# A two-layer hybrid mixer with experts on one core: the mixer's steps in another order, and products that nobody reads beside the norms and the route

## What was changed

The list is written anew, and with it the splits get names of their own. `hi:` and `lo:` steps say where ACT and DVE split a piece; those not named keep their place.

1. `ml_in` is cut into `ml_conv` (the sums) and `ml_in` (the gating); the first split of `gate00` is queued between the two.
2. `ds_topk` does four rounds, the copy of the fox output follows, `ds_topk2` does the other four and the mask.
3. `sum:br1:0`: the first half of `br1`'s gated sums on DVE stands ahead of `rw_tr`. The rwkv bonus product moves ahead of PE's wait for `rw_fm_done`. Of the eight masks the four of rKT come behind the three operations that make XT, and POOL's levels wait for XT.
4. The two lo splits of `gate30` move from ahead of `rw_m1` to behind `rw_m2` and behind `rw_app`.
5. `rw_gn`: gain and bonus are multiplied with the output gate in `rw_state`, so that behind the reciprocal two operations stand instead of five.
6. `keep_busy`: products of 128x128 with 128x256 constants in fp32, whose result nobody reads, on PE ahead of and behind the norms' transposes, behind the router logits, the ranks and the first gather.
7. The first five pairs of the first expert go to the high slots, issued once the branches of layer 1 are summed; the low slots follow.

The diff, cut to its core:

```diff
 SCHEDULE = [
...
-    "z_rw0", "ds_dot0", "part:z_rw1", "ml_D", "ml_in", "z_rw1", "ds_dot1", "part:gate00", "ml_qk", "part:gate00",
-    "fx_L", "part:gate00", "gate00", "ds_topk", "fx_T", "part:gate01", "part:gate01", "fx_O", "ml_T", "gate01", "br0",
+    "z_rw0", "ds_dot0", "part:z_rw1", "ml_D", "ml_conv", "hi:gate00:0", "lo:gate00:0", "ml_in", "z_rw1", "ds_dot1", "part:gate00", "ml_qk", "part:gate00",
+    "fx_L", "part:gate00", "gate00", "ds_topk", "fx_T", "part:gate01", "part:gate01", "fx_O", "ds_topk2", "ml_T", "gate01", "br0",
...
-PAIR_SLOTS = sorted(range(PAIRS_LOW), key=lambda i: LEFT_AT[i]) + list(range(PAIRS_LOW, PAIRS))
+PAIR_SLOTS = list(range(PAIRS_LOW, PAIRS)) + sorted(range(PAIRS_LOW), key=lambda i: LEFT_AT[i])
...
+        sp.wait_ge(sem("merged"), 2 * LAYERS)
...
-            if j < RING_EXPERT and left < FIRST_EXPERT - 1:
+            if j < RING_EXPERT and pair_slot(n) >= PAIRS_LOW:
+                load_pair(None, j, n, None)
+            elif j < RING_EXPERT and left < FIRST_EXPERT - 1:
                 load_pair(None, j, n, left - 1)
...
+        def keep_busy(b, n):
+            for _ in range(n):
+                mm(pb[b][:, 0:256], c_("before"), c_("masks"), start=True, stop=True)
...
                         if b == 0 and kk == 0:
+                            if step == "norm_ffn":
+                                keep_busy(5, 5 if tt == 0 else 2)
+                            else:
+                                keep_busy(3, 6 if tt == 0 else 2)
                             pe.wait_ge(sem("normed"), TT * j + tt + 1)
...
+            keep_busy(5, 3)
...
             ins.then_inc(sem("router_logits"), 1)
+            keep_busy(6, 5)
             pe.wait_ge(sem("took_done"), 1)
...
         route()
+        keep_busy(6, 12)
         pe.wait_ge(sem("main_pick"), 1)
         gather("main_", WIDE[0])
+        keep_busy(6, 2)
...
-            elif s == "ds_topk":
-                for r in range(TOPK // 8):
+            elif s in ("ds_topk", "ds_topk2"):
+                for r in range(TOPK // 16):
...
-                for pre, dst in (("rLT", LQ), ("rKT", KQ)):
+                def masked(pre, dst):
...
+                masked("rLT", LQ)
                 drained(ve, l, "rLT3")
...
                 tt_(XT, XT, c_("ident64")...).then_inc(sem("rw_xt0"), 1)
+                masked("rKT", KQ)
...
+                    if ep == "rS2":
+                        drained(ve, l, "rG")
+                        for blk in range(2):
+                            ts(gain[:, blk, :], gout[:, blk, :], s_(l, "ln_g")[:, blk:blk + 1], ALU.mult)
+                            ins = stt(bon[:, blk, :], bon[:, blk, :], s_(l, "ln_b")[:, blk:blk + 1], gout[:, blk, :], ALU.add, ALU.mult)
...
+                link(tt_(Ys, Yc, gain, ALU.mult))
                 drained(ve, l, "rVar")
                 link(v.reciprocal(lw, lw))
-                link(tt_(Yc, Yc, lw, ALU.mult))
-                for blk in range(2):
-                    ins = ts(Yc[:, blk, :], Yc[:, blk, :], s_(l, "ln_g")..., ALU.mult, s_(l, "ln_b")..., ALU.add)
-                link(ins)
-                link(tt_(Yc, Yc, bon, ALU.add))
-                tt_(yT[:, 1, :, :], Yc, gout, ALU.mult).then_inc(sem("rwkv_out"), 1)
+                link(tt_(Ys, Ys, lw, ALU.mult))
+                tt_(yT[:, 1, :, :], Ys, bon, ALU.add).then_inc(sem("rwkv_out"), 1)
...
-            drained(gp, l, "rLT3")
+            gp.wait_ge(sem("rw_xt0"), l + 1)
```

More of the change, by code:

```diff
@@ L58, with _with_splits @@
     "norm_mix", "z_ml", "z_lat", "z_mvo", "ds_norm", "z_fox", "ds_tr", "ml_gate", "part:z_rw0", "part:z_rw0", "ds_q",
-    "z_rw0", "ds_dot0", "part:z_rw1", "ml_D", "ml_in", "z_rw1", "ds_dot1", "part:gate00", "ml_qk", "part:gate00",
-    "fx_L", "part:gate00", "gate00", "ds_topk", "fx_T", "part:gate01", "part:gate01", "fx_O", "ml_T", "gate01", "br0",
+    "z_rw0", "ds_dot0", "part:z_rw1", "ml_D", "ml_conv", "hi:gate00:0", "lo:gate00:0", "ml_in", "z_rw1", "ds_dot1", "part:gate00", "ml_qk", "part:gate00",
+    "fx_L", "part:gate00", "gate00", "ds_topk", "fx_T", "part:gate01", "part:gate01", "fx_O", "ds_topk2", "ml_T", "gate01", "br0",
     "ml_N", "ds_L", "gate10", "ml_Y", "part:gate11", "part:gate11", "ds_T", "gate11", "ds_O", "part:gate20", "ds_Y",
-    "part:gate20", "rw_mix", "gate20", "rw_lora", "part:gate21", "rw_fm", "part:gate21", "rw_tr", "rw_prod", "gate21",
-    "br1", "rw_x0", "rw_m1", "br2", "rw_m2", "rw_m3", "rw_m4", "rw_m5", "rw_app", "rw_state", "gate30", "rw_Y",
-    "rw_gn", "gate31", "br3", "mrg_tr", "out0", "out1", "norm_ffn",
-]
[3 rows of a table added]
+]
+def _with_splits(steps):
+    groups = [s for s in steps if s in GROUPS or s[:3] == "out"]
+    out, before = [], dict(zip(groups[1:], groups))
+    after = {g: h for h, g in before.items()}
+    for s in steps:
+        if s in after:
+            out += [e for e in (f"hi:{after[s]}:0", f"lo:{after[s]}:0") if e not in steps]
+        out.append(s)
+        if s in after:
+            out += [e for e in (f"hi:{after[s]}:1", f"lo:{after[s]}:1") if e not in steps]
+    return out
+SCHEDULE = _with_splits(SCHEDULE)
 def _episodes():
@@ L909, in rw_tr @@
             branch_half(l, 1)
+            pe.wait_ge(sem("rw_bon_in"), l + 1)
+            begin(pe, l, "rBon")
+            mm(bank("rBon")[:, :], c_("pair_ones"), t0.rearrange("p a b -> p (a b)"), start=True, stop=True)\
+                .then_inc(filled("rBon"), 1)
             pe.wait_ge(sem("rw_fm_done"), l + 1)
@@ L913, in rw_tr @@
             turn("rtK", lambda blk, tt: k2[:, blk, tsl(tt)])
-            begin(pe, l, "rBon")
-            mm(bank("rBon")[:, :], c_("pair_ones"), t0.rearrange("p a b -> p (a b)"), start=True, stop=True)\
-                .then_inc(filled("rBon"), 1)
         def rw_prod(l):
@@ L1547, in _ @@
             for s in SCHEDULE:
-                following = next_split(l, s) if s in SPLIT_GROUPS else None
-                if following is not None:
-                    split_hi(following, FIRST_OF[l, s])
-                step_act(l, s)
-                for group_, at in SPLIT_LATER.items():
-                    if s == at:
-                        split_hi(next_split(l, group_) + 1)
-                if following not in (None, FIRST_DENSE) and s not in SPLIT_LATER:
-                    full(act_e, l, s + "b")
-                    split_hi(following + 1)
+                if s[:3] == "hi:":
+                    _, group_, kk = s.split(":")
+                    earlier = SPLIT_GROUPS[SPLIT_GROUPS.index(group_) - 1]
+                    if kk == "1":
+                        full(act_e, l, earlier + "b")
+                    split_hi(FIRST_OF[l, group_] + int(kk), FIRST_OF[l, earlier] if kk == "0" else None)
+                elif s == "out1" and l == 0:
+                    split_hi(FIRST_DENSE, FIRST_OF[l, s])
+                step_act(l, s)
             if l == 0:
@@ L2060, in _ @@
             for s in SCHEDULE:
[L2061 to L2069 removed]
+                if s[:3] == "lo:":
+                    _, group_, kk = s.split(":")
+                    split_lo(FIRST_OF[l, group_] + int(kk))
+                elif s == "out1" and l == 0:
+                    split_lo(FIRST_DENSE)
+                step_vec(l, s)
             if l == 0:
```

39 lines of the change are left out of this document (13 added, 26 removed), and 3 rows, old and new, of the table SCHEDULE.

## The computation

```
for l in range(2):
    h = rmsnorm(x, norm_mix_g[l])
    z = h @ w_in[l]                       # inputs of four branches, and four gates of width 1024
    y_dsa, y_rwkv, y_mlstm, y_fox = four sequence mixers of z
    merged = sum_n sigmoid(z_gate[n]) * (y_n @ w_branch[l, n])
    x = x + merged @ w_out[l]
    h = rmsnorm(x, norm_ffn_g[l])
    x = x + (swiglu(h, 2816 wide) if l == 0 else moe_swiglu(h, 8 experts, top 2, 3584 wide))
return rmsnorm(x, final_norm_g)
```

## Baseline

| stretch (us from the first instruction) | what | us | PE busy | DVE busy |
|---|---|---|---|---|
| 0 to 12.9 | first loads, first norm | 12.90 | 0.00 | 2.27 |
| 12.9 to 337.85 | mixer of layer 0 | 324.95 | 303.37 | 211.22 |
| 337.85 to 529.2 | dense layer | 191.35 | 187.23 | 95.84 |
| 529.2 to 845.8 | mixer of layer 1 | 316.60 | 295.71 | 204.75 |
| 845.8 to 873.9 | norm and route | 28.10 | 18.47 | 12.57 |
| 873.9 to 990.6 | first expert | 116.70 | 116.70 | 6.14 |
| 990.6 to 1699 | the other seven | 708.40 | 689.97 | 67.69 |
| 1699 to 1711.5 | last norm, store | 12.50 | 1.72 | 5.46 |

### One profiled run, no edit

One profiled execution on the slowest core, in us unless ns is written; L12 is line 12 of the kernel. 1 busy time (PEld: TensorE's weight loads), 2 busy tenths in 40 slices (PEclk: granted clock), 3 DMA queues, 4 the chain that ended last, 5 costly groups with the idle time before them and its releaser, 6 DMA issues.

```text
span 1711.5 us, 34395 instructions
## 1 busy us (share of the span) xinstructions
PE 1613.2 (94%) x15522; PEld 1080.4 (63%) x15522; DVE 605.9 (35%) x1012; ACT 440.6 (26%) x681; POOL 33.1 (2%) x27
## 2 busy tenths in 40 slices
PE   6999989899998999989889999999999999899995
PEld 6977767699987977757655633565335653356431
DVE  3667774645544667684520010100101011010101
ACT  4554523534533554523300010000100001000010
POOL 0000030000000000030000000000000000000000
PEclk9989989999999989999989999999999999999998
DMA  6423412345653423412499999999999999999994
GB/s 267 165 90 135 146 39 102 143 179 195 230 198 139 171 99 123 148 51 99 166 421 383 354 418 428 425 426 424 428 427 425 426 425 428 427 425 426 424 428 194
DMA packets 41106, 472.73 MB, mean 276 GB/s; under 512 B 4544, under 2 KB 4544, under 8 KB 5632
## 3 DMA queue, kind: packets, MB, share of 16 engines
q1 hardware_dynamic: 40592, 468.86, 67.8%
q0 software_dynamic: 368, 1.65, 0.2%
HBM read 469.44 MB, written 1.05 MB: 275 GB/s over the span
## 4 chain that ended last, share of the span: by engine, by line
PE 80%; DVE 9%; DMA 6%; ACT 2%; issue 2%; SPq 0%; DVEq 0%; ACTq 0%
PE bank L592 68%; DMA pairs_high<-stream 5%; DVE arena L1661 3%; PE bank L1192 2%; DVE ring_a_r L1661 2%; PE bank L1247 1%; DVE arena L1667 1%; ACT high_a L1340 1%; DVE xn L1661 1%; PE bank L1206 1%; PE bank L956 1%; PE bank L868 1%; DMA smalls<-small 1%; DVE arena L1664 1%; PE bank L1209 1%
## 5 line engine op out<-in xcount | busy, mean ns | idle before, releaser
L592 PE MATMUL bank<-pairs_high,hsel 128*32 128x256 f32 (+1 forms) x3920 | 310.3, 410 | 2.7 <-DMA pairs_high<-stream 2.7
L592 PEld LDWEIGHTS bank<-pairs_high,hsel 128*32 128x32 f32 (+1 forms) x3920 | 148.4, 114 | 151.3 <-issue 82.9
L1661 DVE TENSOR_TENSOR ring_a_r<-ring_a,high_a 128x2048 fp32r<-128x2048 f32 x82 | 187.2, 2289 | 134.7 <-ACT high_a L1340 134.6
L1661 DVE TENSOR_TENSOR arena<-arena,bank 128x256 f32<-128x256 f32 (+2 forms) x122 | 44.5, 392 | 486.3 <-ACT arena L1594 468.0
L1340 ACT ACTIVATE high_a<-ring_a 128x2048 fp32r<-128x2048 f32 x82 | 156.8, 1913 | 127.8 <-PE bank L592 109.8
L592 PE MATMUL bank<-pairs_low,hsel 128*32 128x256 f32 (+1 forms) x2352 | 186.3, 410 | 0.4 <-DVE hsel L1661 0.4
L1594 ACT ACTIVATE arena<-bank 128x256 f32<-128x256 f32 (+1 forms) x84 | 26.2, 347 | 567.9 <-PE bank L592 567.9
L592 PE MATMUL bank<-high_a,hT_h 128*128 128x512 f32 (+1 forms) x416 | 165.9, 399 | 5.0 <-DVE ring_a_r L1661 4.2
L592 PE MATMUL bank<-hT_h,ring_a_r 128*128 128x256 f32 (+1 forms) x592 | 168.4, 284 | 0.0
L592 PE MATMUL bank<-pairs_high,actT 128*32 128x256 f32 (+1 forms) x1920 | 153.5, 412 | 11.1 <-DMA pairs_high<-stream 11.1
L592 PE MATMUL bank<-ring_a_r,hT_h 128*128 128x512 f32 (+1 forms) x416 | 161.0, 387 | 0.0
(11 more groups left out here) (310 smaller groups left out, 1747.4 us busy)
## 6 DMA issues: line engine op xcount, KB each, us to landing
pairs_high<-stream SPq DMA_DIRECT2D x105, 2048.0 KB, 23.6
pairs_low<-stream SPq DMA_DIRECT2D x63, 2048.0 KB, 23.7
ring_a<-stream SPq DMA_DIRECT2D x107, 1024.0 KB, 4.8
consts<-const SPq DMA_DIRECT2D x1, 1079.0 KB, 7.1
resid<-x SPq DMA_DIRECT2D x1, 1024.0 KB, 5.0
y<-xn SPq DMA_DIRECT2D x2, 512.0 KB, 2.6
smalls<-small SPq DMA_DIRECT2D x1, 824.5 KB, 10.6
smalls<-small POOLq DMA_DIRECT2D x1, 824.5 KB, 5.8
```

The source lines that it names most:

```text
L592: ins = mm(o, lhsT, rhs, start=start, stop=stop)
L1661: return v.tensor_tensor(o, i0, i1, op)
```

## Timing with the edit

Run time went down by 1.5%.

The changed kernel takes 1685.92 us (median of four executions, 1681.92 to 1687.03) against 1710.67 us for the kernel before: a ratio of 0.985, interval 0.9828 to 0.9872. The forecast was 1686.

A forecast was written before the change was run, and what follows sets the result against it. Everything ahead of the first expert was taken to come off one for one, the experts staying unchanged. −6.2 − 13.6 − 3.1 − 1.0 + 1.7 − 4.0 = −26.2 gave 1687.1 profiled, about 1686 median; likeliest range 1680 to 1693.

The forecast's parts named there:

- top-k in two: Copying the fox output four rounds earlier removes br0's 2.37 us wait, twice, plus 1.5 for layer 1's clock: −6.2 us.
- rwkv inverse: Faster XT without POOL beside it, and gate30's splits moved from ahead of rw_m2's sums: −13.6 us over both layers.
- group norm: Two operations instead of five behind the reciprocal shorten br3's 1.84 us wait: −3.1 us over both layers.
- gate00 and the start: gate00's split wait goes but about 2 us return ahead of fx_L, −1.0; unread products at the start, +1.7.
- route: Unread products keep the gather and part of the router at full speed: −4.0 us, 2.7 if the router stays at half.
- pairs: Five pairs issued some 25 us earlier change nothing, as PE paces the first expert: 0; rival 1672, chance 0.03.
- The signs: Right: no idle before br0, under 1.5 us before rw_m3, first expert about 848. Wrong: among others, first transposes after 17 us.
- Moving them saves nothing by itself: Inverse: putting four masks behind XT gains nothing, since rX0 still needs the banks they empty; XT's slowness goes, −2.2 us.
- The price of an unread product: Each 128x128 by 128x256 fp32 product costs PE 0.22 us, at half clock 0.44, taken from br0's 7.10/16.
- The clock in the inverse: Slower rival: closely spaced 64x64 products drop the clock from rX0 through rw_m5, +15 us per layer, 1717; chance 0.06.
- The clock stayed up: Rival: fx_L in both layers and the route run at full speed, giving 1674; chance 0.14.
- The waits did not move: Rival: other DVE work stands behind removed waits, only half of 20.6 us saved, route gives nothing, 1700; chance 0.20.

The follow-up runs named there:

- e1: The changed kernel run again, unedited, for a reference and a second trace: 1686.08 us, ratio 0.9863.
- e5: Changed kernel with all eight top-k rounds and the mask ahead of the fox output's copy again: 1690.25 us, ratio 0.988.
- e6: Changed kernel with both lo splits of gate30 ahead of br1's sums again: 1691.87 us, ratio 0.9893.
- e7: Changed kernel with rKT's four masks ahead of XT and br1's first sums behind XT again, POOL still waiting for XT: 1690.58 us, ratio 0.9885.
- e8: Changed kernel with the first split of gate00 behind the gating of ml_in again: 1689.58 us, ratio 0.9883.
- e3: Changed kernel without the unread products at the very start (norm_mix of layer 0): 1683.59 us, ratio 0.9835.
- e2: Changed kernel without any unread products: 1690.92 us, ratio 0.989.
- e4: Changed kernel with the pairs' slots and issues as in the kernel before: 1685.51 us, ratio 0.9857.
- e9: Kernel before with only the unread products added, at the change's places: 1708.29 us, ratio 0.9992.
- e10: Changed kernel with the eleven unread products at the start replaced by 32 issued during the wait for constants: 1686.42 us, ratio 0.9862.
- e12: e10 plus seven unread products ahead of fx_L and two ahead of each of its last three parts: 1682.86 us, ratio 0.9843.

## Looking back

### Why the prediction was right, and where it was not

The time: 1686 forecast, 1685.92 measured; faster, inside the range. That it fits to 0.1 us is luck: the four executions alone span 5 us, and several parts are off by 1 to 2 us in both directions. In the second trace (e1, 1685.49), which lies at the median, the parts are those of the table but for layer 0's start and fx_L, which lose 3.1 us there in place of 0.0. The start and gate00 together then lose 2.6 where 0.7 was forecast, and the inverse, the route and the norms make up for it with 1.5, 1.1 and 1.1 more than forecast. By parts, forecast against the first trace, which is 4 us under the median:

| part | forecast | trace | undone on the chip |
|---|---|---|---|
| top-k in two | −6.2 | −4.7 by the waits, −1.5 by the clock | e5: 4.3 |
| rwkv inverse | −13.6 | −8.0 and −7.1 | e6: 5.9 (7.3 in that stage); e7: 4.6 (0.9 in that stage) |
| group norm | −3.1 | −2.7 | not undone |
| gate00 and the start | +0.7 | 0.0 and −0.5 | e8: 3.6; e3: −2.4 |
| route | −4.0 | −5.05 | with the norms and the start, e2: 4.9 |
| norms and dense layer | 0 | −1.1 | |
| pairs | 0 | 0 | e4: −0.5 |

(trace: the distance between the same PE instructions in both profiles, such as rw_m4 to the merged transposes for the group norm, 51.49 to 50.17 in layer 0 and 51.5 to 50.13 in layer 1; the two figures are the two layers; the 8.0 and 7.1 are from the fox output product to rw_m4, 119.67 to 109.24 and 120.26 to 109.27, less the top-k's 2.4 and in layer 1 1.5 for br0's clock.)

*The signs.* Those for right came: br0 starts without idle time, rw_m3 too, the first expert begins at 843.08 (846.30 in e1), and 837 us follow. One that I had named for wrong came as well: the first transposes are later than 17 us, 17.07 and 18.33. It is the price of the unread products at the start, below, which e3 puts at 2.4 us net where 1.7 was forecast.

*What bounds it* held: everything ahead of the first expert came off one for one, and the experts and the end took 837 to 838.5 us in every trace. *The pairs* held, by e4.

*The top-k* held in its mechanism and its waits. The 1.5 us for br0's clock in layer 1 did happen in the trace of the change, but e5, with the wait back, has no half clock there, and neither has e9, which has the old order. So the wait alone does not bring it about, and the 1.5 cannot be put down to the edit.

*The inverse* held in sum and in its main steps. "Moving them saves nothing by itself" is true of rX0: in e7, with the masks back ahead of XT, the wait ahead of rw_x0 stays away, so what took it away was POOL's later start. What I charged for br1's sums ahead of the masks, 0.5, is 1.1 us (rw_x0 comes that much earlier in e7, without them). What I had not seen is that POOL's first level, which I had "just as rX0", has no slack left when XT is late: e7 pays 1.67 us for it. The two nearly cancel, so the new place of XT and of br1's sums is worth some 0.4 us a layer. The split's place is the larger step, 7.3 us in e6's trace for both layers. The Trainium skill's page "SBUF — State Buffer" (the rule on the shared port pair) says that a DVE operation with two SBUF inputs and a GpSimd operation that reads SBUF wait for one another. The traces agree that there is a slowing: XT takes 2.12 us alone (2.10 in e7) and 4.34 beside POOL, and br1's sum met it again (1.61 for 0.69); br2 covered it, so the 1692 that the prediction gave for it uncovered did not come.

*The group norm* held by its wait, 1.84 to 0.41 ahead of br3; no run undid it.

*gate00* held: PE loses its time "right there, ahead of fx_L", 1.53 us where 2 were expected. Of the bounds for the clock, the trace took the middle.

*The price of an unread product* was mis-sized by two. I divided br0's 7.10 us by the 16 records that the profile shows. But br0 is eight products, and not the 16 that are also named where the kernel before is described; a product of two fp32 operands leaves two records. (The 32 of the router and of the gather are records of 16 products too; only their durations were used.) One of 256 columns takes 0.43 us at full speed and twice that at half. At the start this was not seen in the sum, since the clock rose at 15.93 already: 4.15 us of delay against the 3.5 forecast. At the route it cost: the five end 1.6 us behind the wait that they were to fill (the ranks begin 3.8 us behind the router's end, before 2.16), the twelve 0.2. The route gave 5 us all the same, as router and gather both ran at full speed, where I had counted half of that. Fewer of them there should give 1.8 us more if the clock stays up with fewer, an estimate from these two; not tried.

*The transposes' rule* that I weighed, of the Trainium skill's page "TensorE: Matmul & The Clock Gate" (on PE transposes), says that a transpose does not count as activity the way a product does. Without products around them the clock fell in the wait of 3.41 us ahead of the transposes (317.89, e2) or among them (519.28), and it stayed at half through them; with products it did not fall there. (In e3, e6, e7 and e10 it fell for 3.41 us some 14 us behind layer 1's first transposes.) No run here tells the transposes from the waits between them, so the rule is neither shown nor refuted. "The router stays at half clock" did not come about.

*The rivals.* The clock in the inverse did not fall: with no wait above 0.69 us in it, rw_x0 to rw_m5 ran at full speed throughout. In e6, with a wait of 3.05 us, it fell for 3.41 us. The clock stayed up but for fx_L and 3.41 us at the route, and e12 shows that it can in fx_L too. The waits did not move, but for the 1.53 ahead of fx_L and the 0.68 in rw_prod.

### What to carry to other kernels

An idle tensor engine that names a short operation as its releaser asks for that operation's place in its queue: here the order of a few operations (a copy, two splits, some masks, a norm's tail) gave four fifths of the gain. Undo edits one at a time, and read the stage that each touches beside the time: with XT and the masks back in the old order the time was 4.6 us longer, and the stage only 0.9; the trace has more half clock at other places. For e5 and e6 the two lie within 1.4 us of one another. Products put in to keep the clock up must fit the wait that they fill, at a price taken from instructions of the same type and not from records.

### What was not expected of the hardware

A product of two fp32 operands appears as two records of PE (32 products of one kind as x64, 16.04 us), so records are not instructions. One and the same program differed between two executions by 3.2 us ahead of the first expert, 3.1 of it where the clock rose at the start (15.93 and 19.11) and in the length of one stretch of half clock (10.24 and 13.65 us). And the clock fell while PE was busy throughout: in fx_L and the weight products right behind it it was at half for 6.83 to 13.65 us in both layers of every trace but e12's, where unread products stand ahead of fx_L and between its parts (PEclk 0.50 over 10.24 us in the changed kernel, 1.00 over 12.10 us in e12).
